# Second layer's mixer: attention units taken by query tile and woven with compression, gate projection and retention

### What does this kernel compute?

```python
def odd_mixer(xn, positions, w_in, ...):
    rq, rk, rv, rg, nq, kc, vc, ksl, vsl, kwn, vwn, ng = _split(xn @ w_in, L1_SPLITS)
    o_ret = retention_chunked(rope(rq), rope(rk) * RET_DK ** -0.5, rv)      # 4 heads
    o_ret = head_layernorm(o_ret, ret_out_norm) * silu(rg)
    q = rope(rmsnorm(nq, nsa_q_norm))                                       # 8 heads, 2 key heads
    kc_blk, vc_blk = compress_tokens(kc, *cmp_k), compress_tokens(vc, *cmp_v)   # blocks of 32 tokens -> 15
    kc_blk = rope(rmsnorm(kc_blk, nsa_kc_norm), end_pos)
    o_cmp, p_cmp = nsa_compressed_branch(q, kc_blk, vc_blk)
    o_slc = nsa_selected_branch(q, ks, vsl, nsa_select_blocks(p_cmp))
    o_win = banded_window_attention(q, kw, vwn, NSA_WINDOW)
    gate = sigmoid(ng)
    o_nsa = gate[..., 0:1] * o_cmp + gate[..., 1:2] * o_slc + gate[..., 2:3] * o_win
    return concatenate([o_ret, o_nsa]) @ w_out

def moe_swiglu(x, router_w, router_b, w_gate, w_up, w_down): ...
```

### What was edited?

The order of the units becomes query tile 0 of both branches (units 2 and 3), then query tile 1 of both (units 4 and 5). The one `attend` step becomes four (`turn_probs`, `weigh_values`, `copy_probs`, `divide` with `take_values`), which the second layer interleaves with the four compression products, the quarters of the gate projection and the retention. Units 2 to 5 keep their probabilities in the ring slot of the first expert load (`spare`), and retention's scores and squares and the compressed branch's rows move to that of the second (`spare2`). Therefore the first two expert loads wait for `mixT_done` 8, the transposes of the mixed rows; the later loads stand behind them in the same queue. Before, the first two waited for the parts of the projection and the compression that used these slots. Retention's output is now copied out of PSUM by ScalarE, and VectorE works on the copy. Unit 2 writes the attention sum first, and the compressed branch is added later.

```diff
                 earlier = [m for m in range(n) if place(m) == place(n)]
-                if place(n) == STAGE and n < L0_FFN:
+                if n in (MOE, MOE + 1):
+                    sp.wait_ge(mixT_done, 8)
+                elif place(n) == STAGE and n < L0_FFN:
                     sp.wait_ge(parts_used, OUT0_Q)
                 elif place(n) == STAGE and n >= MOE:
                     sp.wait_ge(parts_used, OUT1_Q)
...
         UNITS = [(tt, 1024, SV, 0, None) for tt in range(TT)]
-        UNITS += [(tt, 1024, VS_, 1, 1) for tt in range(TT)]
-        UNITS += [(tt, 1536, VW_, 1, 2) for tt in range(TT)]
+        for tt in range(TT):
+            UNITS += [(tt, 1024, VS_, 1, 1), (tt, 1536, VW_, 1, 2)]
+        SCORE_BANKS = [(0, 1), (0, 1, 2, 3), (2, 3), (2, 3), (0, 1, 2, 3), (0, 1, 2, 3)]
...
-        probs = (xT[:, :, :],
-                 ws[:, 0:2048].rearrange("p (h k) -> p h k", h=8))
-        probsT = ws[:, 2048:4096].rearrange("p (k h t) -> p k h t", k=2, h=8)
+        spare = ring[:, place(MOE), :]
+        spare2 = ring[:, place(MOE + 1), :]
+        probs = (xT[:, :, :], ws[:, 0:2048].rearrange("p (h k) -> p h k", h=8))
+        probs += tuple(spare[:, 2048 * i:2048 * (i + 1)].rearrange("p (h k) -> p h k", h=8) for i in (0, 1, 0, 1))
+        probsT = [ws[:, c:c + 2048].rearrange("p (k h t) -> p k h t", k=2, h=8) for c in (2048, 2048, 0, 0, 0, 0)]
...
-        retsc = ws[:, 1024:2560].rearrange("p (b h q) -> p b h q", b=3, h=4)
+        retsc = spare2[:, 0:1536].rearrange("p (b h q) -> p b h q", b=3, h=4)
         linsq = {0: ws[:, 3072:4096].rearrange("p (t c) -> p t c", t=TT),
-                 1: ws[:, 2560:3584].rearrange("p (t c) -> p t c", t=TT)}
+                 1: spare2[:, 1536:2560].rearrange("p (t c) -> p t c", t=TT)}
...
+            compress(0, 0)
             pe.wait_ge(dup_ready, 2)
             pe.wait_ge(head_T_ready, 5)
             turn_k(ps[4:6])
-            project1(7)
-
+            compress(0, 1)
+            pe.wait_ge(head_T_ready, 7)
+            pe.wait_ge(proj_out, 20)
+            scores(2)
+            compress(1, 0)
             pe.wait_ge(ret_rows_ready, 1)
-            pe.wait_ge(head_T_ready, 7)
             for i, bank in ((0, ps[4]), (1, ps[5])):
                 for hp in range(2):
                     for tt in range(TT):
@@ -980,54 +996,83 @@
                         src = pr[:, tt, RQ + 256 * i + hp * P:RQ + 256 * i + (hp + 1) * P]
                         last = nc.tensor.transpose(bank[:, c:c + P], src, ident)
                 last.then_inc(ret_T_done, 1)
...
+            compress(1, 1)
+            pe.wait_ge(probs_ready, 3)
+            scores(3)
+            pe.wait_ge(ret_T_ready, 2)
+            linear_scores(1, ps[4:6], 0, 0, 0)
+            linear_scores(1, ps[4:6], 1, 1, 1)
+            project1(7, (0,))
+            pe.wait_ge(lin_scores_ready, 2 + 4)
+            linear_scores(1, ps[4:6], 0, 1, 0)
+            project1(7, (1,))
             pe.wait_ge(hid_ready, 1)
...
             last.then_inc(cmp_done, 1)
-            pe.wait_ge(ret_T_ready, 2)
-            pe.wait_ge(proj_out, 22)
-            linear_scores(1, ps[0:2], 0, 0, 0)
-            linear_scores(1, ps[0:2], 1, 1, 1)
-            linear_scores(1, ps[2:4], 0, 1, 0)
-            pe.wait_ge(ckv_ready, 1)
-            nc.tensor.transpose(ps[6][:, 0:64], ckdup, ident[0:64, 0:64]).then_inc(ckT_done, 1)
             pe.wait_ge(lin_scores_ready, 2 + 6)
-            for tt in range(TT):
+            turn_probs(2)
+
+            def retain(tt):
+
                 for hh in range(4):
                     blocks = [(0, 0)] if tt == 0 else [(1, 1), (2, 0)]
                     for n, (b, kt) in enumerate(blocks):
-                        last = mm(ps[4 + tt][:, hh * P:(hh + 1) * P], retsc[:, b, hh, :],
+                        last = mm(ps[6][:, hh * P:(hh + 1) * P], retsc[:, b, hh, :],
                                   pr[:, kt, RV + hh * P:RV + (hh + 1) * P], start=(n == 0), stop=(n == tt))
                 last.then_inc(lin_out_done, 1)
+
+            retain(0)
+            project1(7, (2,))
+            pe.wait_ge(ckv_ready, 1)
+            nc.tensor.transpose(ps[7][:, 384:448], ckdup, ident[0:64, 0:64]).then_inc(ckT_done, 1)
+            pe.wait_ge(lin_rows_in, 1)
+            retain(1)
+            turn_probs(3)
+            pe.wait_ge(lin_rows_in, 2)
+            weigh_values(2)
+            project1(7, (3,))
             pe.wait_ge(ckT_ready, 1)
+            pe.wait_ge(probsT_act, groups_before[4] // 2)
...
             last.then_inc(cs_done, 1)
-            scores(2)
+            pe.wait_ge(pv_used, 3)
+            weigh_values(3)
+            pe.wait_ge(proj_out, 22)
+            pe.wait_ge(probs_ready, 4)
+            scores(4)
             pe.wait_ge(cp_ready, 1)
...
+            pe.wait_ge(probs_ready, 5)
+            scores(5)
             pe.wait_ge(cpT_ready, 2)
+            pe.wait_ge(pv_used, 4)
...
-                attend(n, n < 5)
+            turn_probs(4)
+            pe.wait_ge(cpv_used, 4)
+            weigh_values(4)
+            turn_probs(5)
+            turn_mix(1, 0)
+            pe.wait_ge(pv_used, 5)
+            weigh_values(5)
...
@@ ScalarE @@
+            exps(2)
             act.wait_ge(ret_T_done, 2)
             for i, dst in enumerate(linT[1]):
                 A(dst, ps[4 + i][:, :].rearrange("p (j t) -> p j t", j=2), ACT.Copy).then_inc(ret_T_ready, 1)
-            act.wait_ge(proj_out, 22)
-            for tt in range(TT):
-                A(pr[:, tt, RG:RG + 512], pr[:, tt, RG:RG + 512], ACT.Silu).then_inc(silu_ready, 1)
+            act.wait_ge(hid_x, 1)
+            A(hide[:, :, :], hide[:, :, :], ACT.Exp, scale=-2 * 0.7978845608028654).then_inc(hid_e, 1)
+            exps(3)
+            copy_probs(2)
+
+            def copy_retained(tt):
+
+                act.wait_ge(lin_out_done, 2 + tt + 1)
+                A(mix[:, tt, 0:512], ps[6][:, :], ACT.Copy).then_inc(lin_rows_in, 1)
+
+            copy_retained(0)
             act.wait_ge(ckT_done, 1)
-            A(kcT[:, :], ps[6][:, 0:64], ACT.Copy).then_inc(ckT_ready, 1)
+            A(kcT[:, :], ps[7][:, 384:448], ACT.Copy).then_inc(ckT_ready, 1)
+            copy_retained(1)
+            copy_probs(3)
             act.wait_ge(lin_scores_ready, 8)
             act.dma_start(econ, expert_consts).then_inc(expert_consts_in, 16)
+            copy1(7)
+            act.wait_ge(proj_out, 22)
+            for tt in range(TT):
+                A(pr[:, tt, RG:RG + 512], pr[:, tt, RG:RG + 512], ACT.Silu).then_inc(silu_ready, 1)
...
+            exps(4)
             for tt in range(TT):
                 act.wait_ge(cpT_done, tt + 1)
-                A(cpT[:, tt, :, :], ps[6 + tt][0:64, :].rearrange("p (j q) -> p j q", j=4),
+                A(cpT[:, tt, :, :], ps[4 + tt][0:64, :].rearrange("p (j q) -> p j q", j=4),
                   ACT.Copy).then_inc(cpT_ready, 1)
-            exps(2)
-            for n in range(2, 6):
-                attend(n, n < 5)
+            copy_probs(4)
+            exps(5)
+            copy_probs(5)
...
@@ VectorE @@
+            lower_parts(IN1_Q + 20, 4)
+            maxima(2)
...
+            maxima(3)
+
+            def decay_scores(blocks):
+                for i in blocks:
+                    for r in range(2):
+                        bank = ps[4 + r][:, (i % 2) * 256:(i % 2 + 1) * 256]
+                        d0 = (C_RD, C_RD, C_RO)[i]
+                        V.tensor_tensor(retsc[:, i, :, :].rearrange("p (j r) q -> p r j q", r=2)[:, r, :, :],
+                                        bank.rearrange("p (j q) -> p j q", j=2),
+                                        con[:, d0:d0 + 512].rearrange("p (j r q) -> p r j q", j=2, r=2)[:, r, :, :],
+                                        ALU.mult).then_inc(lin_scores_ready, 1)
+
+            dve.wait_ge(lin_scores_done, 2 + 2)
+            decay_scores((0, 1))
             dve.wait_ge(hid_e, 1)
             link(V.tensor_scalar(hid, hide, 1.0, None, ALU.add))
             link(V.reciprocal(hid, hid))
             V.tensor_tensor(hid, hid, hidx, ALU.mult).then_inc(hid_ready, 1)
+            dve.wait_ge(lin_scores_done, 2 + 3)
+            decay_scores((2,))
+            copy_probs(2)
...
+            link(V.memset(cpd, 0.0))
+            divide(2)
+            take_values(2)
+
+            for tt in range(TT):
+                dve.wait_ge(lin_rows_in, tt + 1)
+                step(V.tensor_reduce(hss[:, 4 * tt:4 * tt + 4], mix[:, tt, 0:512].rearrange("p (h c) -> p h c", h=4),
+                                     AX_X, ALU.add))
+            settle()
+            link(V.tensor_scalar(hmu, hss[:, 0:8], 1.0 / P, None, ALU.mult))
+            for tt in range(TT):
+                m = mix[:, tt, 0:512].rearrange("p (h c) -> p h c", h=4)
+                V.tensor_tensor(m, m, spread(hmu[:, 4 * tt:4 * tt + 4], 2, P), ALU.subtract).then_inc(lin_used, 1)
+            copy_probs(3)
+            for tt in range(TT):
```

(193 more changed lines are left out.)

49 lines of the change are left out of this document (19 added, 30 removed).

### What did one profiled run look like?

One profiled execution on the slowest core, in us unless ns is written; L12 is line 12 of the kernel. 1 busy time (PEld: TensorE's weight loads), 2 busy tenths in 40 slices (PEclk: granted clock), 3 DMA queues, 4 the chain that ended last, 5 costly groups with the idle time before them and its releaser, 6 DMA issues.

```text
span 1517.9 us, 20211 instructions
## 1 busy us (share of the span) xinstructions
PE 1438.3 (95%) x7307; PEld 1212.2 (80%) x7308; DVE 1193.3 (79%) x1384; ACT 1020.1 (67%) x1257; POOL 52.3 (3%) x41
## 2 busy tenths in 40 slices
PE   7967999999977889999999999999999999999997
PEld 5856999987856778878888888888888888888886
DVE  5555554555655579989999999999999999999996
ACT  5643444436324267878888888888888888888885
POOL 0110000000101000000000000000000000000000
PEclk9988999999987889999999999999999999999999
DMA  9183353455540269999999999999999999999980
GB/s 350 63 307 111 116 206 123 143 186 195 211 164 1 103 223 380 373 326 376 382 367 370 396 370 364 395 387 348 394 393 343 395 393 340 394 395 342 395 321 16
DMA packets 186718, 434.75 MB, mean 286 GB/s; under 512 B 5520, under 2 KB 13856, under 8 KB 186656
## 3 DMA queue, kind: packets, MB, share of 16 engines
q1 hardware_dynamic: 182736, 425.61, 76.0%
q0 software_dynamic: 2160, 7.87, 2.1%
q10 hardware_dynamic: 1760, 0.45, 0.1%
HBM read 427.62 MB, written 6.29 MB: 286 GB/s over the span
## 4 chain that ended last, share of the span: by engine, by line
PE 90%; DVE 5%; ACT 2%; issue 1%; POOL 1%; DMA 0%; POOLq 0%; SPq 0%; ACTq 0%; DVEq 0%
PE ps L1094 20%; PE ps L1096 20%; PE ps L1095 20%; PE ps L830 3%; PE ps L831 3%; PE ps L832 3%; PE ps L704 2%; PE ps L706 2%; PE ps L705 2%; PE ps L1112 2%; PE ps L814 1%; PE ps L815 1%; PE ps L816 1%; PE ps L741 1%; PE ps L742 1%; PE ps L743 1%
## 5 line engine op out<-in xcount | busy, mean ns | idle before, releaser
L2072 DVE TENSOR_TENSOR wlo<-ring,whi 128x1024 fp32r<-128x1024 f32 x672 | 811.9, 1224 | 60.7 <-ACT whi L1438 12.6
L1438 ACT ACTIVATE whi<-ring 128x1024 fp32r<-128x1024 f32 x672 | 714.0, 1066 | 168.0 <-PE ps L1096 167.5
L1094 PE MATMUL ps<-whi,xehi 128*128 128x512 f32 x896 | 354.3, 395 | 1.7 <-DVE wlo L2072 1.5
L1096 PE MATMUL ps<-wlo,xehi 128*128 128x512 f32 x896 | 350.3, 391 | 0.0
L1095 PE MATMUL ps<-whi,xelo 128*128 128x512 f32 x896 | 350.0, 391 | 0.0
L1094 PEld LDWEIGHTS ps<-whi,xehi 128*128 128x128 f32 x896 | 168.8, 188 | 35.7 <-DVE wlo L2072 1.6
L1096 PEld LDWEIGHTS ps<-wlo,xehi 128*128 128x128 f32 x896 | 168.7, 188 | 35.6
L1095 PEld LDWEIGHTS ps<-whi,xelo 128*128 128x128 f32 x896 | 168.8, 188 | 33.7
L1665 DVE TENSOR_TENSOR flo<-ring,fhi 128x1024 fp32r<-128x1024 f32 x82 | 100.2, 1225 | 104.0 <-ACT fhi L1274 104.0
L1094 PE MATMUL ps<-whi,ehhi 128*128 128x512 f32 x384 | 151.7, 395 | 0.0
L1096 PE MATMUL ps<-wlo,ehhi 128*128 128x512 f32 x384 | 149.8, 390 | 0.0
(11 more groups left out here) (309 smaller groups left out, 1690.8 us busy)
## 6 DMA issues: line engine op xcount, KB each, us to landing
ring<-exp_w_gate_dram SPq DMA_DIRECT2D x56, 2048.0 KB, 9.9
ring<-exp_w_up_dram SPq DMA_DIRECT2D x56, 2048.0 KB, 9.9
ring<-exp_w_down_dram SPq DMA_DIRECT2D x56, 2048.0 KB, 9.8
ring<-ffn_w_gate_dram SPq DMA_DIRECT2D x5, 2048.0 KB, 9.1
ring<-ffn_w_up_dram SPq DMA_DIRECT2D x5, 2048.0 KB, 7.9
ring<-ffn_w_down_dram SPq DMA_DIRECT2D x5, 2048.0 KB, 7.9
ring<-w_in_o_dram SPq DMA_DIRECT2D x5, 2048.0 KB, 7.8
ring<-w_in_e_dram SPq DMA_DIRECT2D x3, 2048.0 KB, 18.9
```

The lines of the kernel that those rows point to most:

```text
L1094: mm(bank, hi, whi[:, q, cols], start=start, stop=False)
L1096: return mm(bank, hi, wlo[:, q, cols], start=False, stop=stop)
L1438: A(whi[:, q, :], ring[:, place(n), q * 1024:(q + 1) * 1024], ACT.Copy).then_inc(whi_ready, 1)
L2072: V.tensor_tensor(wlo[:, q, :], ring[:, place(MOE + r), q * 1024:(q + 1) * 1024], whi[:, q, :].bitcast(F32), ALU.subtract).then_inc(wlo_re ...
```

### How fast was the old version?

| | before |
|---|---|
| time, median of 3 | 1520.58 us (1518.22 to 1522.34) |
| the profiled execution | 1519.76 us |
| its span | 1517.9 us |
| TensorE busy | 1438.3 us (95%) |
| VectorE busy | 1193.3 us (79%) |
| ScalarE busy | 1020.1 us (67%) |
| share of the chain that ended last | PE 90%, DVE 5%, ACT 2% |
| HBM read | 427.62 MB |

### Faster or slower?

Faster: a run takes 0.56% less time than it did.

The change made the kernel faster: 1512.8 us median (1511.47 to 1513.44, 4 runs) against 1520.96 us (1518.22 to 1522.34, 4 runs of before). The ratio is 0.9944, with a 95% interval of 0.9933 to 0.9956, so about 8 us.

A forecast was written before the change was run, and what follows sets the result against it. TensorE's work between compression and output projection was taken as the bound: 67 us at full clock + 14 idle + 7 for the lowered clock = 88 us in place of 100, about 12 saved, so 1509 us, range 1501 to 1516.

The forecast's parts named there:

- the weave: Compression and gate quarters, 25 us of dense work, placed between steps of units 2 and 3, should hide those units.
- Idle time left in the tail: Units 4 and 5, one chain at the end with only the compressed branch as filler: some 14 us idle.
- the clock term: In the chain of units 4 and 5 before the output projection: about 7 us lost to a lowered clock.
- The 67: From compression to output projection: full-clock floor of TensorE's work, 27 + 40 = 67 us against 100.
- The late expert loads: Five loads start near 484 us, not 400; the last two end near 526, ahead of the first expert at 537.
- The strongest way to the other side: At the experts, DMA 0.97 busy: if the ring starts them empty, 29 us come back, ending near 1527 us.

### Why was the prediction right, and which term was off?

The forecast was 1509 us, faster by about 12 us; measured were 1512.8 us, faster by 8 us, inside the range of 1501 to 1516. The mechanism held, and one term of the sum was about half of what was measured.

**The main cause of the gain is the weave.** It was forecast that the compression and the gate projection, 25 us of dense products, would cover the chains of VectorE and ScalarE in attention units 2 and 3 (query tile 0), and so they do. From 401.01 to 440.82 us TensorE is busy 39.81 of 39.81 us at a clock of 1.00, and idle time between the start of the compression and the output projection fell from 22.22 to 13.11 us. With the gate projection alone put back in one piece, and the rest of the change kept, the kernel took 1526.15 us, 13.5 us above the change; with all compression products ahead of the units as well it took 1531.61 us, 18 us above it. Both are slower than the kernel before, so order by query tile, banks and ring slots, all kept in those two kernels, don't bring the gain. By these builds the dense pieces between the steps are worth 18 us, and what else the change brings is 10 us slower than the kernel before while the instruction lists of VectorE and ScalarE stay as laid out for the weave.

**Idle time left in the tail: right.** It was forecast that units 4 and 5 run as one chain at the end, with only the compressed branch between, and leave 14 us idle. Measured were 13.11 us, 11.57 of them in that chain and in the mixed rows behind it. Not foreseen was where it begins. VectorE takes retention's mean and subtracts it ahead of its copy of unit 3's probabilities, and TensorE waits 1.54 us for that copy.

**The step that failed is the clock term.** 7 us were forecast for the lowered clock, and about 13 were lost. The stretch was summed as 67 us of products at full clock + 14 idle + 7 = 88 us, and took 93.09 us. The products were busy 79.98 us, 13 us above the 67.

No row was given for the 7; by the same count the kernel before had lost 11 us (77.91 us busy above the same 67), and the change took nothing of that away. The dense products stood first in the kernel before too, in its first 27 us; the weave spreads them over 39.81 us and leaves none for the tail. The last 53.28 us stand at a clock of 0.66, where the kernel before had 0.78 over its last 73 us. The 67 itself was sound: busy time times granted clock, summed in steps of 0.25 us, gives an estimate of 66 us of products at full clock in both kernels.

Putting 12 products that nobody reads at six places of the tail took 9.3 us off the busy time of the kernel's own products, at a clock of 0.92 for 0.81, and brought the kernel to 1503.83 us, which shows that this much of the loss was the clock's. Of the four falls in the changed kernel two came inside idle gaps, of 3.61 and 2.68 us, and these two are gone with the gaps filled. The other two stayed. One came 2.2 us behind a gap of 1.54 us, and came all the same with that gap filled. The one ahead of the values of unit 4, at about 468.5 us, came with no gap above 0.25 us since 458.96 us. So the long gaps are one cause, and what made the clock fall at the two other places stays open.

The Trainium skill, in TensorE: Matmul & The Clock Gate, section "Why this matters for your kernels", warns that idle gaps between bursts of products bring the lower clock. The trace agrees for the gap of 3.61 us, and differs ahead of the values of unit 4, whose 32 products took 7.06 us, where the same number in unit 5 took 3.76 us; here the measurement decides.

**The late expert loads: right, and shown.** It was forecast that the loads, held back until the mixed rows are transposed, still land before the experts need them. The strongest way to the other side was a ring that starts the experts empty, with 29 us lost there; its price of 1527 us doesn't follow, as 29 us on top of the forecast are 1538 us. The loads began at 492.75 us, not at 484, the seventh was issued at 518.90 us, and the first expert started at 542.13 us. DMA was 1.04 busy from 530 to 535 us and 0.41 from 535 to 540 us, so they ended some 5 us (an estimate) ahead of it. The experts took 969.37 us in both kernels. With the wait for the loads put into the kernel before, alone, the ratio to it was 0.9995 (0.9985 to 1.0004).

**The part behind the stretch: unchanged,** 48.03 us for 48.07. It starts at the lower clock before and after: the first product of the output projection took 0.79 us in both traces.

### What carries over to other kernels?

Find the dense products that wait for nothing, cut them into pieces of the size of the waits, and put one piece at each wait of a chain that runs through the other engines; here four pieces of 2.8 us were worth 13.5 us. Look then at what is left behind the last piece: once the dense work is used up a sparse tail is left, and there a gap can cost twice, by its length and by the clock of the products after it. A piece kept for the tail may be worth more than one at the front; that wasn't tried here, only with added products. A prefetch that was held back by 93 us cost nothing here, since all of its loads fit in the stretch before their first use: seven loads of 2 MB in 48 us.

### What did the runs show of the hardware beyond expectation?

- Products that nobody reads can pay for themselves: 12.33 us of them made the kernel about 9.6 us faster, 5.34 us of it between the compression and the output projection and 3.84 us behind. Of the latter, the output projection took 22.28 us for 24.61 us (489.44 to 511.72, and 494.10 to 518.71 us), and the router's 32 small products 4.53 us for 6.05 us.
- The clock also fell where no gap was left. With the gap of 1.54 us filled by two products, TensorE had been busy without a gap since the start of the compression at 401.69 us, lately with the 32 products of 15 columns (1.96 us) and the values of unit 3, and still the clock fell at about 446.1 us and was 0.51 from 447.6 to 453.0 us, with 5.40 of 5.40 us busy; during the four added products behind it, 453.0 to 456.7 us, it was 1.00. It fell a second time at about 466.6 us, beside a gap of 0.25 us, with 3.50 of 3.75 us busy before it. Both falls stand 1.0 to 1.4 us behind a run of 32 small products (of 15 columns, and of 32 rows by 64 columns). Whether those make it fall wasn't tried.
